# Modulation of a two-layer trunk: formed turned by TensorE alone, instead of by TensorE and VectorE

## The chip, the cores and the metric

One program runs on one core of a Trainium2 chip. The engines are TensorE (PE, with its weight loads shown apart as PEld), VectorE (DVE), ScalarE (ACT), GpSimd (POOL) and SyncE (SP). They run side by side and wait for each other through semaphores. The metric is the device time of one execution in microseconds. Everything is float32.

## The reference, cut to what matters

Two kinds of tokens go through two layers: 128 context tokens (one tile) and 256 latent tokens (two tiles). Each layer has its own weights; the latent tokens use the condition `c`, the context tokens `c_ctx`. Each layer forms six modulation vectors of 1024 from its condition:

```
sh1, sc1, g1, sh2, sc2, g2 = split(silu(cond) @ w_mod + b_mod, 6)     # w_mod: 1024 x 6144 per layer
mix  = token_mixing(x * (1 + sc1) + sh1)          # w_in, four branches, gates, w_out
x    = layer_norm_affine(alpha * x + g1 * mix)
ffn  = peer_ffn(x * (1 + sc2) + sh2)              # 8 heads x 16 experts per token, gathered rows
x    = layer_norm_affine(alpha * x + g2 * ffn)
```

The expert layer chooses 128 experts per token and sums over them: gelu(h . u_e) * gate_e * v_e. The rows u_e and v_e have 1024 elements and are gathered per token from tables in HBM.

## The kernel before

The work is four stages: 0 is the context in layer 0, 1 the latent tokens in layer 0, 2 the context in layer 1, 3 the latent tokens in layer 1. `stage_items` writes a stage's items in order: modulation, normalised rows turned (`hT`), seven slices of the projection (`proj`), norms, gates, attention, mix, layer norm (`ln1`), query products (`pq`), scores (`ps`) and the choice of experts (`topk`). `work` joins the stages and moves some latent projections into stage 0.

Beside that runs a list of expert steps. A step handles two experts of one tile, so a tile has 64 steps. GpSimd fetches the rows of u and v (each 512 KB for 128 tokens), DVE forms the dot products, ACT a diagonal of weights (`wdiag`), and PE adds the row with two matmuls of 512 columns (L694); DVE adds some of the rows itself (L1232). `schedule` deals the steps over the work items in proportion to `cost`, and every engine walks the one resulting list `PROGRAM` in order. A step or an item that waits on an engine therefore holds up all that stands behind it there.

Weights come by SP in slots of 1 MB, two per modulation part or projection slice. Until the scores of stage 0 there are eight slots, three of them `wring` and five in the space of the expert rows (`ring`). After that there are the three of `wring`. SP fetches ahead in the order in which PE uses the slots, as soon as a slot's last reader is done.

The 6144 columns of w_mod are twelve parts of 512. Each layer's result has to lie turned, in `modT[l]`: 48 columns of 128 elements, times two conditions. A part is formed in one of two ways:

- By PE (`mod`, L733): 8 matmuls with the two conditions as weights and 512 moving columns, into 2x512 of PSUM. DVE or ACT copies it out, and four small turns (L745) bring it into `modT`.
- By DVE (`macc`, L1303 and L1306): 16 instructions of 128x512 multiply the weight slots by the condition, one column of it per instruction. Eight matmuls with a column of ones (L748) then sum over the partitions and turn the result.

Parts 0 to 3 of each layer, and 10 and 11 of layer 1, are formed by PE. Parts 4 to 9 are formed by DVE beside the projections of stages 0 and 2, and so are 10 and 11 of layer 0, which stand within the query stage of stage 0 (L942). Parts 10 and 11 hold g2 and are read only when a tile's experts are finished (`fg`).

Of the kernel before, what the change touches and what calls it, by code (L numbers as in the profile page):

```python
# [14 lines left out]
P = 128  # L15
# [169 lines left out]
def mod_stage(l):  # L185

    return CONTEXT[l]


def modt(l, j):  # L190
    return ("modt", mod_stage(l), j, l)


def mod_by_vector(l, j):
    return 4 <= j < (12 if l == 0 else 10)


def mod_items(l, parts):

    out, parts = [], list(parts)  # L200
    for n, j in enumerate(parts):
        if mod_by_vector(l, j):
            out += [("macc", mod_stage(l), j, k, l) for k in range(2)] + [modt(l, j)]
        else:
            out += [("mod", mod_stage(l), j, l)] + ([modt(l, parts[n - 1])] if n else [])
    return out if mod_by_vector(l, parts[-1]) else out + [modt(l, parts[-1])]


def stage_items(m):
# [63 lines left out]
def cost(x):  # L273

    T = len(STAGES[x[1]][1])
    return {"mod": 7, "modt": 1, "macc": 6, "hT": 1, "proj": 7, "norms": 12 * T, "gate": 1.8 * T, "sgu": 1, "tt": 1,
# [78 lines left out]
def evacuator(x):  # L355
# [5 lines left out]
    if kind in ("mod", "modt"):  # L361
        return "v" if x[2] < 10 or mod_by_vector(x[3], x[2]) else "a"
# [8 lines left out]
NO_PSUM = ("begin", "macc", "norms", "outs", "ln1_rows", "ln1", "topk", "step", "fsum", "fin")  # L371
# [18 lines left out]
for _x in WORK:  # L390
# [3 lines left out]
    elif _x[0] == "macc":  # L394
        SLOTS += [("mod", _m, _x[4], _x[2], _x[3])]
# [19 lines left out]
HEAD_LAST = max(n for n, s in enumerate(SLOTS) if s[1] == 0)  # L415
# [9 lines left out]
def last_item(s):  # L425

    m, T = s[1], len(STAGES[s[1]][1])
    if s[0] == "mod":
        return ("modt" if mod_by_vector(s[2], s[3]) else "mod", m, s[3], s[2])
# [34 lines left out]
class Views:  # L464


    def __init__(self, work, words, T, base):
# [48 lines left out]
        else:  # L516
            self.modacc = region(take(1024), 1024).rearrange("p (c n) -> p c n", c=2)
# [31 lines left out]
def build(nc, a, outs):  # L549
    with ExitStack() as ctx:  # L550
# [29 lines left out]
        ones = consts[:, K_ON:K_ON + 1]  # L580
# [11 lines left out]
        def h2_of(t):  # L592
# [10 lines left out]
        macc_ready, xn_ready, norms_ready, new_ready, kb_ready = (  # L603
            sem(n) for n in ("macc_ready", "xn_ready", "norms_ready", "new_ready", "kb_ready"))
# [32 lines left out]
        with nc.Block() as block:  # L637
            @block.sync
            def _(sp):
# [7 lines left out]
                for n, s in enumerate(SLOTS):  # L647
                    if W_BEFORE[n] is not None:
# [3 lines left out]
                        elif before[0] == "mod" and mod_by_vector(before[2], before[3]):  # L652
                            sp.wait_ge(macc_ready, 8 * before[2] + before[3] - 3)
                        else:
                            full(sp, last_item(before))
# [11 lines left out]
            def _(pe):  # L667
# [30 lines left out]
                def expert_work(it):  # L698
# [8 lines left out]
                    elif kind in ("fg", "fl"):  # L707
# [3 lines left out]
                        if kind == "fg":  # L711
                            evacuated(pe, modt(l, 11))
# [6 lines left out]
                for it in PROGRAM:  # L719
# [9 lines left out]
                    if kind == "mod":  # L729
                        out = room(it)  # L730
                        w = [slot(("mod", m, it[3], it[2], k), 4) for k in range(2)]
                        for k in range(KD):
                            last = nc.tensor.matmul(out[0:2, :], silu[:, k, :], w[k // 4][:, k % 4, :], start=(k == 0), stop=(k == KD - 1))  # L733
                        last.then_inc(psum_full, 1)
                    elif kind == "modt":
                        j = it[2]
                        out = room(it)
                        by_vector_ = mod_by_vector(it[3], j)
                        if not by_vector_:
                            evacuated(pe, ("mod", m, j, it[3]))  # L740
                        else:
# [1032 lines left out]
```

## Time and profile before

| | us |
|---|---|
| median of 3 runs (3461.33 to 3470.24) | 3467.64 |
| profiled execution | 3469.5 |
| its span | 3467.7 |
| PE busy | 2605.9 (75%) |
| DVE busy | 2163.4 (62%) |
| POOL busy | 1748.9 (50%) |
| mean granted TensorE clock | 0.877 of full |

The span falls into a head up to about 372 us, in which stage 0 runs without expert rows, then stage 1 beside the experts of the context tile (to about 1040), stage 2 beside those of two latent tiles (to about 2070), stage 3 beside the context tile of layer 1, and from about 2760 on the last two tiles' experts alone. Busy time over the whole span is a mean over these stretches. [...] A float32 matmul leaves two records in the trace, so the counts of PE in the trace are twice those of the program.

### The profile page before, as it was taken

The page shows a single profiled execution, that of the slowest core. Times are in us where ns is not written, and L with a number is a line of the kernel's source. Part 1 is how long each engine was busy: PE and PEld are TensorE (multiplying, and loading weights), DVE is VectorE, ACT ScalarE, POOL GpSimd, SP SyncE. Part 2 cuts the span into 40 slices and gives each one's busy share as a digit, 9 for nine tenths or more (in the row PEclk, how much of TensorE's full clock was granted, in tenths as well). Part 3 has the DMA queues.
Part 4 walks back from the last instruction along what each step waited for, and adds up shares of the span by engine and source line. Part 5 has one row for each costly group of instructions (what it writes and reads, how often), then busy time and mean ns, then how long its engine had stood idle before and what let it go on. Part 6 is the DMA issues. An engine that isn't in the chain of part 4 may idle for free.

```text
span 3467.7 us, 29938 instructions
## 1 busy us (share of the span) xinstructions
PE 2605.9 (75%) x8932; PEld 1488.6 (43%) x8932; DVE 2163.4 (62%) x5368; ACT 719.3 (21%) x1825; POOL 1748.9 (50%) x1540
## 2 busy tenths in 40 slices
PE   7897957889765677567886669898978666666666
PEld 2585535666542223245643224565746322222222
DVE  4524587664678965654448952666665878645554
ACT  1120114441111110033111111254211211111111
POOL 0000275443447864434347863554443677767775
PEclk9898988989978888888898779999989889988888
DMA  7655597877769999977889987887876899999997
GB/s 312 260 201 217 213 348 292 293 257 296 284 247 351 341 352 351 332 278 297 337 336 380 338 307 273 315 307 276 332 262 252 319 348 350 360 356 360 373 369 283
DMA packets 262815, 1071.01 MB, mean 309 GB/s; under 512 B 29824, under 2 KB 30592, under 8 KB 233728
## 3 DMA queue, kind: packets, MB, share of 16 engines
q0 software_dynamic: 221184, 805.40, 63.1%
q1 hardware_dynamic: 38304, 253.14, 19.0%
q10 hardware_dynamic: 3168, 10.55, 0.8%
q8 instruction: 74, 1.21, 0.1%
q14 instruction: 85, 0.70, 0.1%
HBM read 1065.67 MB, written 3.31 MB: 308 GB/s over the span
## 4 chain that ended last, share of the span: by engine, by line
PE 40%; DVE 22%; POOL 14%; issue 11%; DMA 10%; another core or an unknown queue 2%; ACT 1%; SPq 0%; DVEq 0%; ACTq 0%; POOLq 0%
PE psum L783 10%; POOL ring L1656 8%; PE psum L694 8%; PE psum L771 6%; DMA wring<-in_wpack 6%; POOL work L1656 5%; PE psum L942 5%; DVE ring L1209 4%; DVE work L1306 3%; DMA ring<-in_peer_v,experts 2%; PE psum L921 2%; PE psum L733 2%; DVE work L1209 2%; PE psum L805 2%
## 5 line engine op out<-in xcount | busy, mean ns | idle before, releaser
L694 PE MATMUL psum<-ring,wdiag 128*128 128x512 f32 x1772 | 977.0, 692 | 425.7 <-ACT wdiag L988 197.9
L1656 POOL DMA_INDIRECT ring<-in_peer_u,experts x488 | 580.1, 1189 | 997.7 <-DVE dots L1209 454.6
L1656 POOL DMA_INDIRECT ring<-in_peer_v,experts x620 | 680.5, 1098 | 498.7 <-PE psum L694 310.1
L694 PEld LDWEIGHTS psum<-ring,wdiag 128*128 128x128 f32 x1772 | 365.0, 218 | 947.6 <-issue 676.5
L1209 DVE CUSTOM_DVE_ANT_0 work<-work 128x1024 f32<-128x1024 f32 x280 | 337.4, 1223 | 122.1 <-DMA work<-in_peer_u,experts 103.1
L1656 POOL DMA_INDIRECT work<-in_peer_u,experts x280 | 322.0, 1150 | 113.2 <-issue 82.0
L783 PE MATMUL psum<-work,wring 128*128 128x256 f32 (+1 forms) x1760 | 337.7, 351 | 38.9 <-DMA wring<-in_wpack 32.0
L1209 DVE CUSTOM_DVE_ANT_0 ring<-ring,work 128x1024 f32<-128x1024 f32 x232 | 279.4, 1222 | 122.8 <-DMA ring<-in_peer_u,experts 100.8
L1209 DVE CUSTOM_DVE_ANT_0 ring<-ring,h2a 128x1024 f32<-128x1024 f32 x256 | 304.6, 1221 | 57.2 <-DMA ring<-in_peer_u,experts 53.3
L783 PEld LDWEIGHTS psum<-work,wring 128*128 128x128 f32 x1760 | 296.5, 203 | 92.5 <-issue 63.0
L978 ACT ACTIVATE acts<-dots 128x2 f32<-128x2 f32 x384 | 77.7, 203 | 1160.4 <-DVE dots L1209 847.3
L694 PE MATMUL psum<-work,wdiag 128*128 128x512 f32 x444 | 239.7, 678 | 87.6 <-DMA work<-in_peer_v,experts 42.8
L771 PE MATMUL psum<-wring,work 128*128 128x512 f32 (+1 forms) x544 | 235.9, 594 | 80.3 <-DMA wring<-in_wpack 74.9
L1232 DVE SCALAR_TENSOR_TENSOR acc<-ring,wts,acc 128x1024 f32<-128x1024 f32 x171 | 219.1, 1281 | 23.0 <-issue 16.8
L1656 POOL DMA_INDIRECT work<-in_peer_v,experts x148 | 166.2, 1123 | 86.7 <-issue 58.0
L988 ACT ACTIVATE wdiag<-consts,wts 128x128 f32<-128x128 f32 x554 | 198.5, 387 | 12.8 <-remote 6.9
L771 PEld LDWEIGHTS psum<-wring,work 128*128 128x128 f32 x544 | 108.3, 211 | 202.8 <-issue 125.4
L694 PEld LDWEIGHTS psum<-work,wdiag 128*128 128x128 f32 x444 | 92.7, 220 | 232.3 <-issue 157.8
L1617 DVE SCALAR_TENSOR_TENSOR work<-work,psum 128x256 f32<-128x256 f32 (+1 forms) x128 | 44.9, 352 | 195.7 <-PE psum L805 171.4
L942 PE MATMUL psum<-work,wring 128*128 128x256 f32 (+1 forms) x800 | 145.2, 342 | 0.2 <-DMA wring<-in_wpack 0.2
L942 PEld LDWEIGHTS psum<-work,wring 128*128 128x128 f32 x800 | 130.0, 191 | 17.5 <-issue 4.3
L1081 ACT ACTIVATE work<-psum,cols 128x256 f32<-128x256 f32 (+1 forms) x128 | 53.4, 420 | 320.8 <-PE psum L783 297.2
(200 smaller groups left out, 2895.4 us busy)
## 6 DMA issues: line engine op xcount, KB each, us to landing
wring<-in_wpack SPq DMA_DIRECT2D x175, 1024.0 KB
ring<-in_wpack SPq DMA_DIRECT2D x45, 1024.0 KB, 7.1
wring<-in_wpack SPq DMA_DIRECT2D x20, 512.0 KB
ring<-in_peer_v,experts POOLq DMA_INDIRECT x620
ring<-in_peer_u,experts POOLq DMA_INDIRECT x488
work<-in_peer_u,experts POOLq DMA_INDIRECT x280
work<-in_rows ACTq DMA_DIRECT2D x4, 1024.0 KB
wring<-in_wpack SPq DMA_DIRECT2D x3, 896.0 KB
```

The lines of the kernel that those rows point to most:

```text
L694: last = nc.tensor.matmul(psum[:, 6 + q, :], wdiag[:, SUM_NO[e] % SMALL, :], row(V_SLOT[e])[:, 512 * q:512 * (q + 1)], start=(e % KSEL == ...
L733: last = nc.tensor.matmul(out[0:2, :], silu[:, k, :], w[k // 4][:, k % 4, :], start=(k == 0), stop=(k == KD - 1))
L771: last = nc.tensor.matmul(outb[i][:, 0:width], v.hT[:, kk, i * P:(i + 1) * P], w[:, k, 0:width], start=(kk == 0), stop=(kk == KD - 1))
L783: last = nc.tensor.matmul(out[:, 0:N], w[k // 4][:, k % 4, n % 4 * P:(n % 4 + 1) * P], v.hT[:, k, :], start=(k == 0), stop=(k == KD - 1))
L805: last = nc.tensor.matmul(out[:, 0:N], w[:, k, n % 4 * P:(n % 4 + 1) * P], v.outT[b][:, k, :], start=(k == 0), stop=(k == BRANCH_K[b] - 1))
L942: last = nc.tensor.matmul(outb[n][:, 0:N], w[:, k, n * P:(n + 1) * P], v.hT[:, kk, :], start=(kk == 0), stop=(kk == KD - 1))
L978: nc.scalar.activation(acts[:, s:s + PAIR], dots[:, s:s + PAIR], ACT.Gelu).then_inc(gelu_ready, 1)
L988: nc.scalar.activation(wdiag[:, d % SMALL, :], ident, ACT.Identity, scale=wts[:, e % SMALL:e % SMALL + 1])\
L1209: nc.vector.tensor_tensor_reduce(u, u, h2_of(t), 1.0, 0.0, ALU.mult, ALU.add, dots[:, e % SMALL:e % SMALL + 1]).then_inc(dots_ready, 1)
L1232: ins = nc.vector.scalar_tensor_tensor(out=acc[:, :], in0=v_row, scalar=w, in1=acc[:, :], op0=ALU.mult, op1=ALU.add)
L1306: ins = nc.vector.scalar_tensor_tensor(out=v.modacc[:, c, :], in0=w[:, k, :], scalar=s_, in1=v.modacc[:, c, :], op0=ALU.mult, op1=ALU.add)
L1656: pool.indirect_dma_start(row(slot), None, a[table], index).then_inc(got[slot], 16)
```

## The change

Every part of both layers is now one item `mod` by PE, and there is no `macc`, no `modt`, no `modacc` tile. The roles are exchanged: the weight slots are loaded as the stationary operand, 128x128 at a time, and the two conditions move, two columns per matmul. A part is 4 x 8 matmuls into 128x8 of PSUM, which is already turned. DVE adds the bias and writes `modT`.

Parts 0 to 9 keep their places. Parts 10 and 11 of layer 0 go from stage 0's query stage to stage 1, after the latent tokens' first layer norm. The costs in the planner change with it (`mod` 5 instead of 7, and `macc` 6 and `modt` 1 no longer exist).

```diff
-def mod_by_vector(l, j):
-    return 4 <= j < (12 if l == 0 else 10)
+def mod(l, j):
+
+    return ("mod", (2 * l if l or j < 10 else 1), j, l)
...
-        out += mod_items(l, range(4))
+        out += [mod(l, j) for j in range(4)]
     out += [("hT", m, i, q) for i in range(T) for q in range(2)]
     for j in range(7):
         out += [("proj", m, j, i) for i in range(T)]
-        if m in CONTEXT:
-
-            out += ([modt(l, 3 + j)] if j else []) + ([("macc", m, 4 + j, k, l) for k in range(2)] if j < 6 else [])
+        if m in CONTEXT and j < 6:
+            out.append(mod(l, 4 + j))
...
-        out += [("ln1", m, i)] + [("h2T", m, i, q) for q in range(2)]
+        out += [("ln1", m, i)] + ([mod(0, 10), mod(0, 11)] if (m, i) == (1, 0) else []) + [("h2T", m, i, q) for q in range(2)]
...
-        if m in CONTEXT and c == 3:
-            out += mod_items(l, [10]) + mod_items(l, [11])
+        if m == 2 and c == 3:
+            out += [mod(1, 10), mod(1, 11)]
...
                     if kind == "mod":
                         out = room(it)
                         w = [slot(("mod", m, it[3], it[2], k), 4) for k in range(2)]
-                        for k in range(KD):
-                            last = nc.tensor.matmul(out[0:2, :], silu[:, k, :], w[k // 4][:, k % 4, :], start=(k == 0), stop=(k == KD - 1))
-                        last.then_inc(psum_full, 1)
...
                         for n in range(4):
-                            if not by_vector_:
-                                last = nc.tensor.transpose(out[:, 2 * n:2 * n + 2], v.modacc[0:2, j % 2, n * P:(n + 1) * P], ident[0:2, 0:2])
-                            else:
-                                for c in range(2):
-                                    last = nc.tensor.matmul(out[:, 2 * n + c:2 * n + c + 1], v.modacc[:, c, n * P:(n + 1) * P],
-                                                            ones, start=True, stop=True)
+                            for k in range(KD):
+                                last = nc.tensor.matmul(out[:, 2 * n:2 * n + 2], w[k // 4][:, k % 4, n * P:(n + 1) * P], silu[:, k, :],
+                                                        start=(k == 0), stop=(k == KD - 1))
                         last.then_inc(psum_full, 1)
```

The planner's list moves expert steps with the costs. So many steps stand ahead of an item, before and now:

| item | before | now |
|---|---|---|
| first layer norm of stage 1 | 53 | 52 |
| first query product of stage 1 | 57 | 57 |
| begin of stage 2 | 104 | 107 |
| first projection of stage 2 | 108 | 110 |
| norms of stage 2 | 124 | 121 |
| branch outputs of stage 2 (`outs`) | 142 | 140 |
| first query product of stage 2 | 150 | 148 |
| choice of experts in stage 2, first and last | 156, 179 | 154, 179 |
| begin of stage 3 | 196 | 196 |

From the begin of stage 3 on the two lists are alike. In the rows below, L771 is the projection, L756 turns the normalised rows, L748 turns a part by DVE.

PE's order in the head, before, from the turning of the normalised context rows to the gates:

```order
L756 MATMUL psum<-consts,work 128x128 x8
L771 MATMUL psum<-wring,work 128x512 x8
L771 MATMUL psum<-ring,work 128x512 x8
L756 MATMUL psum<-consts,work 128x128 x16
L748 MATMUL psum<-consts,work 128x1 x8
L771 MATMUL psum<-wring,work 128x512 x8
L748 MATMUL psum<-consts,work 128x1 x8
L771 MATMUL psum<-ring,work 128x512 x8
L748 MATMUL psum<-consts,work 128x1 x8
```

The same engine and place now, from the second projection on; L715 is the turning of rows, L730 the projection, L707 the new modulation:

```order
L730 MATMUL psum<-ring,work 128x512 x8
L715 MATMUL psum<-consts,work 128x128 x16
L707 MATMUL psum<-silu,ring 128x2 x32
L730 MATMUL psum<-wring,work 128x512 x8
L707 MATMUL psum<-silu,wring 128x2 x4
L707 MATMUL psum<-silu,ring 128x2 x4
```

Where 8 matmuls of one column stood between two projections, 32 of two columns stand now; where a part's two halves lie in different rings, its rows alternate between them in fours.

PE's order in stage 1, before, from the last mix (L921) to the transposes of the first and the second tile (L756); L694 is the expert rows:

```order
L921 MATMUL psum<-wring,work 128x512 x16
L694 MATMUL psum<-ring,wdiag 128x512 x4
L756 MATMUL psum<-consts,work 128x128 x4
L694 MATMUL psum<-ring,wdiag 128x512 x2
L756 MATMUL psum<-consts,work 128x128 x4
L694 MATMUL psum<-ring,wdiag 128x512 x2
L756 MATMUL psum<-consts,work 128x128 x8
L930 MATMUL psum<-consts,work 128x128 x16
```

The same place now (L880 is the mix, L667 the expert rows, L715 the transposes):

```order
L880 MATMUL psum<-wring,work 128x512 x16
L667 MATMUL psum<-ring,wdiag 128x512 x4
L707 MATMUL psum<-silu,wring 128x2 x32
L667 MATMUL psum<-ring,wdiag 128x512 x2
L707 MATMUL psum<-silu,wring 128x2 x32
L715 MATMUL psum<-consts,work 128x128 x4
L667 MATMUL psum<-ring,wdiag 128x512 x2
L715 MATMUL psum<-consts,work 128x128 x4
```

The two parts stand ahead of the first tile's transposes, with one step's expert rows between them.

## Rows read from the trace of the kernel before

**Rows 1.** The page: busy time of each engine, and the chain by engine.

```profile
PE 2605.9 (75%) x8932; PEld 1488.6 (43%) x8932; DVE 2163.4 (62%) x5368; ACT 719.3 (21%) x1825; POOL 1748.9 (50%) x1540
...
PE 40%; DVE 22%; POOL 14%; issue 11%; DMA 10%; another core or an unknown queue 2%; ACT 1%; SPq 0%; DVEq 0%; ACTq 0%; POOLq 0%
```

**Rows 2.** Busy us per stretch; last PE clock, DMA share, GB/s.

```profile
67.00:136.00 69.00, 54.68 (x193) 33.80 (x193) 54.81 (x95) 5.59 (x13) 0.00 (x0) 0.81 0.68 265
...
910.00:980.00 70.00, 70.00 (x329) 57.33 (x329) 27.90 (x49) 9.44 (x27) 29.55 (x26) 1.00 0.85 325
...
1040.00:1250.00 210.00, 128.21 (x211) 49.28 (x210) 195.23 (x600) 37.19 (x101) 163.10 (x139) 0.81 0.95 346
1250.00:1304.00 54.00, 43.25 (x103) 10.65 (x101) 25.37 (x56) 8.08 (x20) 29.13 (x25) 0.90 0.93 353
1304.00:1480.00 176.00, 109.01 (x292) 51.74 (x292) 111.37 (x197) 13.32 (x47) 78.61 (x66) 0.82 0.91 340
1480.00:1690.00 210.00, 161.05 (x847) 118.75 (x848) 102.81 (x281) 65.68 (x164) 85.24 (x80) 0.85 0.78 297
...
1835.00:2070.00 235.00, 152.18 (x291) 61.12 (x289) 195.97 (x516) 39.27 (x114) 181.27 (x153) 0.81 0.96 351
```

**Rows 3.** Timeline of PE in the head: start, us, line, operation, shape.

```profile
14.45 12.17 PE L733 MATMUL psum<-wring,silu 128*2 128x512 f32 x24 [14.45 <-DMA wring<-in_wpack]
...
37.61 7.03 PE L733 MATMUL psum<-ring,silu 128*2 128x512 f32 x16
...
48.36 8.83 PE L771 MATMUL psum<-wring,work 128*128 128x512 f32 x16 [1.46 <-DVE work L1288]
...
69.27 1.84 PE L748 MATMUL psum<-consts,work 128*128 128x1 f32 x16
...
83.93 9.92 PE L771 MATMUL psum<-ring,work 128*128 128x512 f32 x16
...
96.32 8.81 PE L771 MATMUL psum<-wring,work 128*128 128x512 f32 x16
...
121.85 4.61 PE L771 MATMUL psum<-wring,work 128*128 128x160 f32 x16
132.47 3.55 PE L748 MATMUL psum<-consts,work 128*128 128x1 f32 x16 [6.00 <-DVEq L1311]
135.88 2.06 PE L783 MATMUL psum<-work,wring 128*128 128x128 f32 x8
```

**Rows 4.** Timeline of PE in the query stage of stage 0.

```profile
339.67 3.55 PE L748 MATMUL psum<-consts,work 128*128 128x1 f32 x16 [10.48 <-DVEq L1311]
```

**Rows 5.** Timeline of DVE in the same stage.

```profile
329.31 0.88 DVE L1303 TENSOR_SCALAR work<-wring,silu 128x512 f32<-128x512 f32 x2
330.11 9.36 DVE L1306 SCALAR_TENSOR_TENSOR work<-wring,silu,work 128x512 f32<-128x512 f32 x14
```

**Rows 6.** Short stretches of the head, columns as in rows 2.

```profile
94.50:96.30 1.80, 1.75 (x16) 1.78 (x17) 0.00 (x0) 0.00 (x0) 0.00 (x0) 1.00 0.49 77
...
180.00:185.00 5.00, 4.79 (x35) 4.00 (x33) 3.84 (x20) 2.23 (x11) 0.00 (x0) 1.00 0.85 277
185.20:188.50 3.30, 3.19 (x16) 2.93 (x16) 0.71 (x3) 1.36 (x7) 0.00 (x0) 0.50 0.84 350
...
315.00:318.20 3.20, 0.04 (x1) 0.00 (x0) 3.12 (x7) 0.00 (x0) 0.00 (x0) 1.00 0.65 207
318.30:325.60 7.30, 0.00 (x0) 0.00 (x0) 7.14 (x11) 0.00 (x0) 0.00 (x0) 0.50 0.45 191
```

**Rows 7.** Timeline of PE in stage 1, from the last mix on.

```profile
870.38 3.60 PE L694 MATMUL psum<-ring,wdiag 128*128 128x512 f32 x8
881.89 1.09 PE L756 MATMUL psum<-consts,work 128*128 128x128 f32 x4 [7.91 <-DVE work L1277]
```

**Rows 8.** Waits of PE from 1250 to 1480: total, times, longest.

```profile
PE psum L771 <- DMA wring<-in_wpack: 56.1, 7, 12.5
```

**Rows 9.** DMA from 1250 to 1480 us.

```profile
DMA packets 17561, 78.88 MB, mean 343 GB/s; under 512 B 1951, under 2 KB 1951, under 8 KB 13841
```

More of the change, by code:

```diff
@@ L182, in middle_order @@
         yield from rest
[L185 to L191, printed above, removed]
-def mod_by_vector(l, j):
-    return 4 <= j < (12 if l == 0 else 10)
[L198 to L203, printed above, removed]
-        else:
-            out += [("mod", mod_stage(l), j, l)] + ([modt(l, parts[n - 1])] if n else [])
-    return out if mod_by_vector(l, parts[-1]) else out + [modt(l, parts[-1])]
+def mod(l, j):
+    return ("mod", (2 * l if l or j < 10 else 1), j, l)
 def stage_items(m):
@@ L275, in cost @@
     T = len(STAGES[x[1]][1])
-    return {"mod": 7, "modt": 1, "macc": 6, "hT": 1, "proj": 7, "norms": 12 * T, "gate": 1.8 * T, "sgu": 1, "tt": 1,
+    return {"mod": 5, "hT": 1, "proj": 7, "norms": 12 * T, "gate": 1.8 * T, "sgu": 1, "tt": 1,
             "mq": 2, "kv": 1, "mqt": 1, "mkt": 1, "s": 1.5, "pt": 1, "o": 1, "ot": 1, "br": 0.6 * T, "outs": 8, "gb": 1.5,
@@ L360, in evacuator @@
         return "av"[x[2] % 2]
-    if kind in ("mod", "modt"):
-        return "v" if x[2] < 10 or mod_by_vector(x[3], x[2]) else "a"
+    if kind == "mod":
+        return "a" if x[3] and x[1] == 0 else "v"
     if kind == "tt":
@@ L368, in evacuator @@
     return FIXED_BY[kind]
-NO_PSUM = ("begin", "macc", "norms", "outs", "ln1_rows", "ln1", "topk", "step", "fsum", "fin")
+NO_PSUM = ("begin", "norms", "outs", "ln1_rows", "ln1", "topk", "step", "fsum", "fin")
 ITEMS = [x for x in PROGRAM if x[0] not in NO_PSUM]
@@ L414 @@
 HEAD_SLOTS = W_RING + RINGS * D // W_SLOT
-HEAD_LAST = max(n for n, s in enumerate(SLOTS) if s[1] == 0)
+HEAD_LAST = SLOT_OF["sub", 0]
 W_PLACE, W_USE, W_BEFORE, _last = [], [], [], {}
@@ L428, in last_item @@
     if s[0] == "mod":
[L429 removed]
+        return ("mod", m, s[3], s[2])
     if s[0] == "in":
@@ L602, in build @@
         dve_step = sem("dve_step")
-        macc_ready, xn_ready, norms_ready, new_ready, kb_ready = (
-            sem(n) for n in ("macc_ready", "xn_ready", "norms_ready", "new_ready", "kb_ready"))
+        xn_ready, norms_ready, new_ready, kb_ready = (sem(n) for n in ("xn_ready", "norms_ready", "new_ready", "kb_ready"))
         cols_ready = sem("cols_ready")
@@ L1036, in _ @@
                             shift_scale(it, *((0, 8) if kind == "hT" else (24, 32)))
-                    elif kind == "mod" and it[2] >= 10:
+                    elif kind == "mod" and EVAC_BY[INDEX[it]] == "a":
                         full(act, it)
-                        if it[3]:
-                            full(act, modt(it[3], 9))
-                        taken(nc.scalar.copy(v.modacc[0:2, it[2] % 2, :], bank(it)[0:2, :]))
-                    elif kind == "modt" and EVAC_BY[INDEX[it]] == "a":
-                        full(act, it)
+                        act.wait_ge(cols_ready, DEPTH)
                         j = it[2]
@@ L1290, in shift_scale @@
                     taken(last)
-                def mod_products(m, j, half, l):
-                    v = VIEW[m]
-                    if half == 0:
-                        full(dve, modt(l, j - 1))
-                    n = SLOT_OF[("mod", m, l, j, half)]
-                    dve.wait_ge(w_ready[W_PLACE[n]], 16 * W_USE[n])
-                    w = weights(n, W_SLOT).rearrange("p (k n) -> p k n", k=4)
-                    for k in range(4):
-                        for c in range(2):
-                            s_ = silu[:, 4 * half + k, c:c + 1]
-                            if half == 0 and k == 0:
-                                ins = nc.vector.tensor_scalar(v.modacc[:, c, :], w[:, k, :], s_, None, ALU.mult)
-                            else:
-                                dve.wait_ge(dve_step, steps[0] - 1)
-                                ins = nc.vector.scalar_tensor_tensor(out=v.modacc[:, c, :], in0=w[:, k, :], scalar=s_,
-                                                                     in1=v.modacc[:, c, :], op0=ALU.mult, op1=ALU.add)
-                            step(ins)
-                    if half == 1:
-                        sync()
-                        dve.sem_inc(macc_ready, 1)
                 def rotate(dst, src, t, groups, half, kc, ks, hold):
@@ L1483, in _ @@
                             normalised(m, i, i)
-                    elif kind == "mod" and it[2] < 10:
-                        full(dve, it)
-                        if it[2] > 1:
-                            full(dve, modt(it[3], it[2] - 2))
-                        elif it[3]:
-                            full(dve, modt(0, 11))
-                        taken(nc.vector.tensor_copy(v.modacc[0:2, it[2] % 2, :], bank(it)[0:2, :]))
-                    elif kind == "modt" and EVAC_BY[INDEX[it]] == "v":
+                    elif kind == "mod" and EVAC_BY[INDEX[it]] == "v":
                         j, l_ = it[2:]
```

26 lines of the change are left out of this document (4 added, 22 removed).

## The prediction

> **What bounds the kernel now.** I read the shares of busy time first, then the stages, then the chain of waits. TensorE (PE) is busy 75% of the span, VectorE (DVE) 62%, and the chain that ended last lies 40% on PE and 22% on DVE [rows 1]. So no engine bounds the whole, and each stage has to be read by itself [rows 2]. Four stretches matter.
>
> The head runs until the first experts are chosen, and no expert row is fetched in it. From 67 to 136 us it alternates projection and modulation: PE is busy 54.7 of 69 us, DVE 54.8, DMA 0.68. Here DVE's products set the pace. The gate products begin at 135.88, after the last modulation part [rows 3]. From 315 to 343 PE stands idle but for two turns of 3.55 us, since DVE forms parts 10 and 11 [rows 4, 5].
>
> The latent stage of layer 0 (to about 975 us) ends PE-bound: PE is busy 70.0 of 70 us from 910 to 980.
>
> From 1040 to 2070 us the rows of two latent tiles (256 experts, 1 MB of rows each) are fetched beside stage 2. DMA is busy 0.95, 0.93, 0.91, then only 0.78 in the attention part, and 0.96 at the end [rows 2]. Bytes bound this stretch, with some room in the attention part.
>
> The third latent stage and the tail after it (2070 to 3467) have neither modulation nor moved steps. I carry them over unchanged.
>
> **What the change costs per part.** A modulation part is one slice of 512 of w_mod. A part by PE before is 8 matmuls of 512 columns, 7.03 us at the full clock [rows 3], and four small turns. A part by DVE is 16 instructions: 0.88 us for two and 9.36 for fourteen [rows 5], 10.2 us together, and then 8 turning matmuls of one column: 1.84 us at the full clock, 3.55 at half (16 records, since each fp32 matmul leaves two) [rows 3, 4].
>
> The new form is 32 matmuls per part, each with a fresh 128x128 weight load and 2 moving columns. The trace has no such matmul. The nearest is the turn, with the same load and one column: 1.84/8 = 0.23 us each at the full clock and 3.55/8 = 0.444 at half. The bounds of a part are then 32 x 0.23 = 7.4 us and 32 x 0.444 = 14.2 us. Below 7.4 is excluded, since the load is the same. Evacuation is one DVE add of 8 columns either way, and the 2x512 copies go. DVE loses 14 x 10.2 = 143 us of work, but only in the head is that work what PE waits for.
>
> **Which clock.** The granted clock decides between 7.4 and 14.2, so I looked for stretches in which PE is busy with small matmuls only [rows 6]. From 94.5 to 96.3 PE was busy 1.75 of 1.8 us with a turn, and the projection after it was given half the clock at first and took 8.81 us instead of 7.03 [rows 3]. From 180 to 185 it was busy 4.79 of 5 us with the narrow matmuls of the attention heads, at 1.00, and then was given 0.50. After the last wide matmul at 315.0 the clock fell 3.2 us later. A busy PE with few moving columns is therefore treated like an idle one. I take it that a modulation part keeps the full clock for 3.3 us after a projection, does 3.3/7.4 = 0.45 of its work in it, and the rest at half: 3.3 + 0.55 x 14.2 = 11.1 us. The projection after it starts at half: 9.92 us instead of 7.03, as after turns today [rows 3]. Opening the kernel, the parts run at half throughout, because nothing wide comes before them.
>
> [...]
>
> **Head.**
> - Opening: four parts took from 14.45 to 44.6, 30.1 us. Now 4 x 14.2 = 56.8. With the turns of the normalised rows the first projection begins at 75 instead of 48.4: +27.
> - Six times projection and part: 6 x (9.9 + 11.1) = 126 us; then 2 us of latent transposes and 4.6 for the last, narrow projection [rows 3]. 75 + 132.6 = 207.6 instead of 135.9. So the shift has grown to +72. Weights cost nothing more: 4 MB in 21 us is 200 GB/s, and rows 2 show 265 in this stretch.
> - From the gates to the query stage nothing moves: DVE's norms ran beside gates and latent projection and still do.
> - Parts 10 and 11 leave: PE no longer waits and turns from 315.0 to 343.2 [rows 4, 6], 28.2 us, and the matmuls after them are spared their start at half clock, for which I take the 9.92 - 7.03 = 2.9 us that a projection lost. -31.
> - Head: +72 - 31 = +41.
>
> **Latent stage of layer 0.** The two parts now stand between the last mix and the transposes of the first normalised tile, one expert step between them. PE is free at 874.0 and today waits until 881.9 for DVE's normalisation [rows 7], so 7.9 us of cover. Two parts: 3.3 us at full clock, then 2 - 0.45 = 1.55 parts at 14.2 = 22 us. They end near 899, and the transposes, with the step moved ahead of them left out, come 17 us late less about 1 for the warm transposes: +16. Queued behind: DVE evacuates part 11 before it scales the first tile and before the layer norm of the second, so that second wait does not shrink. From there PE is full to 980, and the first rows of tile 1 wait for the choice after it. Bounds: 0 (all under DVE's work) to 28 - 7.9 = 20.5.
>
> **Stage 2.** Costs of the planner changed, so steps move: 107 instead of 104 of them ahead of this stage, 12 instead of 20 from there to its norms. Before, this is 1250 to 1480, 230 us with 78.9 MB [rows 2, 9]. A step brings 2.1 MB, or 210 us/37 = 5.7 us in the DMA-bound stretch from 1040 to 1250, which holds 37. Afterwards: the same 4 us ahead of the first part; four parts at 14.2 with three steps, 61 us; six times projection 9.9, part 11.1 and 1.6 steps of matmuls at about 2.5, 25 each and thus some 152. Sum 217, 13 less than before, with 8 steps fewer in it. PE spent 56.1 us there waiting for weights [rows 8]; that goes, and PE itself is late next. The eight steps cost 8 x 5.7 = 45 us elsewhere: three ahead (DMA 0.95, full price 17), two or three in the attention part with its room at 0.78 (half price, 7), the rest while the context's experts are chosen (DMA 0.96, 13). Parts 10 and 11 in the query stage add 2 x 2.5. 17 + 7 + 13 + 5 = 42, less 13, is +29. Bounds: 0, if the bytes alone set the end, which are the same; +50, if every part costs 14.2 and the three weight buffers are late too.
>
> **Sum.** The profiled execution took 3469.5 us (span 3467.7), 1.9 over the median of the runs. 3469.5 + 41 + 16 + 29 = 3556; to the median, 3554.
>
> **Rivals.**
> 1. *Stage 2 hides its share.* All as above, but the moved steps fall into idle DMA time: 3554 - 29 = 3525. For it: DMA 0.78 in the attention part. Against: three steps go where DMA is at 0.95.
> 2. *The clock stays full: faster.* [...] Opening 4 x 7.4 = 29.5 (-1), six times 7.03 + 7.4 = 86.6 (gates at 138, +2), parts 10 and 11 gone (-31), latent stage 14.7 - 7.9 = +7, stage 2 DMA-bound (-5): -28, or 3440. Against it stand the three stretches in rows 6.
> 3. *PE stays at half in the projections too.* Then a pair costs 13.9 + 14.2 = 28 instead of 21: +42 in the head and more in stage 2, 3600. For it: the last turn of the head, 3.55 us, and the first gates after it, 2.06 us for eight records, still ran at half [rows 3]. Against: a projection that began at half took 8.81 or 9.92 us and not the 2 x 7.03 of half throughout, so wide matmuls brought the clock back within it.
>
> **Chances.** Forecast 0.52, its own range 3535 to 3580. Rival 1 0.22, rival 2 0.13, rival 3 0.09; something between 1 and 2 (3460 to 3500) 0.04. Range for 8 in 10: 3480 to 3600, which leaves out rival 2 and the tail of rival 3. A change under 0.3% (10 us) can't be told from none here. Faster 0.12, within it 0.03, slower 0.85.
>
> **What would show it.** The modulation line's first 128 matmuls should take some 57 us from 14.45. The first projection should begin near 75, the gates near 208, the first expert fetch 41 us later than before. In the latent stage the parts should take 22 to 28 us between mix and transposes. The granted clock should lie well under 0.8 in the head. If those first matmuls take under 0.3 us each, the clock step is wrong and rival 2 holds. If the begin of the third stage is late only by what head and latent stage lost, rival 1 holds.

## The result and the profile after

The changed kernel takes 3556.61 us (median of 10 runs, 3544.4 to 3570.86), the kernel before 3467.06 (10 runs, 3451.31 to 3477.6). The ratio is 1.0261, interval 1.0237 to 1.0286: slower by 2.6%. The forecast was 3554. Two executions in all the runs below stand apart and enter no ratio: one of e6_rows took 8712.08 us, with a median of 1844 ns for a matmul of the expert rows where e10_rows_again, the same program, has 592, and one of the kernel before, measured beside e9 and e10, took 4408.69 us; what slowed them stays open.

The page of the changed kernel: busy time of each engine, and the chain by engine and by line (L707 is the modulation, L667 the expert rows, L730 the projection, L742 the gates, L901 the query products).

```profile
PE 2793.4 (79%) x10044; PEld 1725.3 (49%) x10044; DVE 2017.1 (57%) x5138; ACT 719.5 (20%) x1817; POOL 1732.5 (49%) x1540
...
PE 44%; issue 18%; DVE 13%; POOL 13%; DMA 9%; another core or an unknown queue 2%; ACT 1%; SPq 0%; ACTq 0%; DVEq 0%; POOLq 0%
POOL ring L1580 8%; PE psum L742 8%; PE psum L707 8%; PE psum L667 8%; PE psum L730 6%; DMA wring<-in_wpack 5%; PE psum L901 5%; POOL work L1580 5%; PE psum L880 2%; DVE ring L1163 2%; PE psum L764 2%; DMA ring<-in_peer_u,experts 1%; DMA ring<-in_peer_v,experts 1%; DVE work L1163 1%
```

Against [rows 1], VectorE lost 146 us of work and TensorE gained 187. VectorE's share of the chain fell from 22% to 13%, and the new modulation line alone is 8% of the chain.

The timeline of PE in the head of the changed kernel (start, us, line, shape; 64 records are one part of 32 matmuls):

```profile
13.90 15.49 PE L707 MATMUL psum<-silu,wring 128*128 128x2 f32 x72 [13.90 <-DMA wring<-in_wpack]
...
39.49 29.15 PE L707 MATMUL psum<-silu,ring 128*128 128x2 f32 x136
...
71.92 8.85 PE L730 MATMUL psum<-wring,work 128*128 128x512 f32 x16 [1.46 <-DVE work L1242]
...
103.86 13.65 PE L707 MATMUL psum<-silu,ring 128*128 128x2 f32 x64
117.37 10.00 PE L730 MATMUL psum<-wring,work 128*128 128x512 f32 x16
...
147.83 11.22 PE L707 MATMUL psum<-silu,ring 128*128 128x2 f32 x64
...
200.41 4.61 PE L730 MATMUL psum<-wring,work 128*128 128x160 f32 x16
204.82 1.20 PE L742 MATMUL psum<-work,wring 128*128 128x128 f32 x8
```

The opening four parts take until 68.6 us, where [rows 3] have the old form done at 44.6. All of it runs at the rate of 29.15/136 = 0.214 us per record (the first 72 at 15.49/72 = 0.215). The part at 103.86, for which the trace has a granted clock of 0.50, has the same rate, 13.65/64 = 0.213; at 1.00 eight records take 0.89 us (last section), or 0.111 each. The weight loads agree: 333 ns each (mean) until 68.6 us, as from 104.5 to 117.3 at 0.50, against 192 from 81.0 to 83.9 at 1.00. So this is the half clock, 0.50, and rate and loads have to tell it: the trace has no record of the granted clock before 75.4 us, and a stretch there, as from 40 to 68, shows 1.00 for want of a record. After that PE is busy almost without a gap and still slow. The third column from the end, the granted clock, shows it in stretches of the changed kernel (columns: PE, PEld, DVE, ACT, POOL busy; granted clock, DMA share, GB/s):

```profile
72.00:205.00 133.00, 129.56 (x513) 97.74 (x514) 8.54 (x25) 8.51 (x17) 0.00 (x0) 0.69 0.49 182
...
1040.00:1250.00 210.00, 131.31 (x252) 52.14 (x252) 195.34 (x586) 39.21 (x101) 153.18 (x128) 0.79 0.87 315
1250.00:1480.00 230.00, 190.01 (x679) 128.08 (x679) 91.78 (x232) 24.05 (x65) 99.48 (x91) 0.72 0.84 314
```

PE is busy 129.6 of 133 us in the head at a mean clock of 0.69; [rows 2] have 0.81 for the shorter stretch before. VectorE, busy 54.8 of 69 us there before, now does 8.5 of 133. In stage 2 the granted clock falls from 0.84 to 0.72 and the DMA share from 0.91 to 0.84, against this stretch of the kernel before:

```profile
1250.00:1480.00 230.00, 152.26 (x394) 62.39 (x392) 136.75 (x252) 21.40 (x67) 107.74 (x90) 0.84 0.91 343
```

The next table follows the loss through the program. A mark is the start of the first matmul of its kind in a stage, except "mix", which is the end of the last. Each column is the shift against the kernel before, in us, read from PE's timelines of one profiled execution each. "Gating" is the `sgu` item of a stage, "turned" the first transposes of normalised rows, and "tile 0 summed" the end of the context tile's experts in layer 0.

| kernel | gating, stage 0 | scores, stage 0 | mix, stage 1 | query, stage 1 | tile 0 summed | rows turned, stage 2 | gating, stage 2 | scores, stage 2 | begin, stage 3 | last tile |
|---|---|---|---|---|---|---|---|---|---|---|
| before, at | 159 | 368 | 871 | 906 | 1026 | 1306 | 1517 | 1831 | 2074 | 3453 |
| changed | +66.7 | +36.4 | +17.9 | +43.9 | +41.5 | +69.9 | +50.3 | +69.7 | +88.0 | +86.4 |
| e1_wide | +0.9 | -29.6 | -41.3 | -28.4 | -30.9 | -7.9 | -57.6 | -51.0 | -35.2 | -28.1 |
| e2_back | +61.3 | +56.7 | +51.9 | +51.9 | +49.5 | +82.6 | +62.0 | +77.0 | +86.0 | +80.4 |
| e3_steps | +71.7 | +41.3 | +35.6 | +61.9 | +61.9 | +78.3 | +88.4 | +95.3 | +95.2 | +91.3 |
| e4_move | +0.8 | -30.0 | -42.6 | -16.3 | -16.2 | -12.0 | -9.9 | -12.4 | -13.6 | -18.9 |
| e5_layer0 | +1.9 | -28.2 | -43.1 | -30.1 | -32.5 | +3.1 | -18.3 | -1.8 | +13.0 | +5.2 |
| e7_late | +3.9 | -26.2 | -42.0 | -35.7 | -31.9 | -14.0 | -63.8 | -57.3 | -43.5 | -41.3 |
| e8_deal | +0.4 | +0.6 | -15.1 | -9.6 | -9.6 | -9.5 | -9.8 | -12.6 | -12.1 | -21.9 |
| e10_rows_again | +5.6 | -10.4 | -15.2 | -12.9 | -15.2 | +1.8 | -40.6 | -52.2 | -41.4 | -52.7 |
| e9_both | +5.2 | -27.1 | -40.9 | -34.8 | -31.2 | -12.3 | -55.2 | -70.3 | -64.2 | -66.7 |

The changed kernel loses 36 us in the head, wins 18 back before the mix of stage 1, loses 26 between mix and query products, and 44 in stage 2. From the begin of stage 3 on nothing changes.

That last stretch also says how far a mark can be trusted. All these programs have the same list there, and yet between the last two columns single profiles shift by -11.3 (e10_rows_again) to +7.1 us (e1_wide). A difference of a few us between two rows of the table may be chance. The profiled execution can also lie off its kernel's median: e8_deal's by -17, e3_steps's by -13, e2_back's by -11 and e1_wide's by +8 us.

### The profile page after: what moved, and what is told of

Its sections match the earlier page's. It is cut to its first block, busy times and chain, and to the rows that moved or that the text cites. A ratio compares the mean times of both kernels' runs of the same rounds, so it can differ in the third digit from the quotient of the medians.

```text
span 3554.2 us, 31870 instructions
## 1 busy us (share of the span) xinstructions
PE 2793.4 (79%) x10044; PEld 1725.3 (49%) x10044; DVE 2017.1 (57%) x5138; ACT 719.5 (20%) x1817; POOL 1732.5 (49%) x1540
## 4 chain that ended last, share of the span: by engine, by line
PE 44%; issue 18%; DVE 13%; POOL 13%; DMA 9%; another core or an unknown queue 2%; ACT 1%; SPq 0%; ACTq 0%; DVEq 0%; POOLq 0%
POOL ring L1580 8%; PE psum L742 8%; PE psum L707 8%; PE psum L667 8%; PE psum L730 6%; DMA wring<-in_wpack 5%; PE psum L901 5%; POOL work L1580 5%; PE psum L880 2%; DVE ring L1163 2%; PE psum L764 2%; DMA ring<-in_peer_u,experts 1%; DMA ring<-in_peer_v,experts 1%; DVE work L1163 1%
## 5 line engine op out<-in xcount | busy, mean ns | idle before, releaser
L667 PE MATMUL psum<-ring,wdiag 128*128 128x512 f32 x1772 | 992.9, 701 | 424.7 <-DMA ring<-in_peer_v,experts 181.1
L667 PEld LDWEIGHTS psum<-ring,wdiag 128*128 128x128 f32 x1772 | 367.4, 220 | 950.9 <-issue 648.3
L742 PE MATMUL psum<-work,wring 128*128 128x256 f32 (+1 forms) x1760 | 332.3, 348 | 36.5 <-DMA wring<-in_wpack 34.4
L1580 POOL DMA_INDIRECT work<-in_peer_u,experts x280 | 303.0, 1082 | 95.5 <-issue 83.5
L742 PEld LDWEIGHTS psum<-work,wring 128*128 128x128 f32 x1760 | 293.0, 201 | 86.4 <-issue 58.2
L667 PE MATMUL psum<-work,wdiag 128*128 128x512 f32 x444 | 252.9, 712 | 95.8 <-ACT wdiag L947 42.1
L707 PE MATMUL psum<-silu,wring 128*128 128x2 f32 x1088 | 202.7, 322 | 40.3 <-DMA wring<-in_wpack 40.3
L730 PE MATMUL psum<-wring,work 128*128 128x512 f32 (+1 forms) x544 | 228.5, 581 | 4.4 <-DVE work L1242 4.4
L707 PEld LDWEIGHTS psum<-silu,wring 128*128 128x128 f32 x1088 | 202.3, 291 | 53.2 <-issue 53.2
L667 PEld LDWEIGHTS psum<-work,wdiag 128*128 128x128 f32 x444 | 97.7, 232 | 249.1 <-issue 171.9
L730 PEld LDWEIGHTS psum<-wring,work 128*128 128x128 f32 x544 | 107.5, 209 | 121.1 <-issue 115.7
```

What stands on the lines that cost most here:

```text
L667: last = nc.tensor.matmul(psum[:, 6 + q, :], wdiag[:, SUM_NO[e] % SMALL, :], row(V_SLOT[e])[:, 512 * q:512 * (q + 1)], start=(e % KSEL == ...
L707: last = nc.tensor.matmul(out[:, 2 * n:2 * n + 2], w[k // 4][:, k % 4, n * P:(n + 1) * P], silu[:, k, :], start=(k == 0), stop=(k == KD - 1))
L730: last = nc.tensor.matmul(outb[i][:, 0:width], v.hT[:, kk, i * P:(i + 1) * P], w[:, k, 0:width], start=(kk == 0), stop=(kk == KD - 1))
L742: last = nc.tensor.matmul(out[:, 0:N], w[k // 4][:, k % 4, n % 4 * P:(n % 4 + 1) * P], v.hT[:, k, :], start=(k == 0), stop=(k == KD - 1))
L1580: pool.indirect_dma_start(row(slot), None, a[table], index).then_inc(got[slot], 16)
```

## The experiments

Each time stands beside the kernel before, measured together with it: 3464.35 for e1 to e4, 3470.72 for e5 to e8, 3468.73 for e9 and e10 (3465.89 without the execution of 4408.69). Between groups compare the ratios and not the times.

**e1_wide: only the number of moving columns.** The same 32 weight loads, but 128 columns move.

```diff
-                                last = nc.tensor.matmul(out[:, 2 * n:2 * n + 2], w[k // 4][:, k % 4, n * P:(n + 1) * P], silu[:, k, :],
+                                last = nc.tensor.matmul(out[:, n * P:(n + 1) * P].rearrange("p (r c) -> p r c", c=2),
+                                                        w[k // 4][:, k % 4, n * P:(n + 1) * P], spread(silu[:, k, :].unsqueeze(1), 1, 64),
                                                         start=(k == 0), stop=(k == KD - 1))
```

(VectorE reads the same eight result columns out of the wider result.)

> The changed kernel, but each modulation matmul moves the two conditions 64 times over: 128 columns instead of 2, same 32 weight loads per part, same result columns read. Clock theory: with columns moving PE keeps the full clock, so a part costs about 7.4 us instead of 11 to 14. The opening four parts take about 33 us instead of 54.6, six pairs of projection and part 14.4 instead of 20.6 each (-37), parts 10 and 11 about -10, stage 2 -10 to -30: 3465 us (3440 to 3485), and the granted clock in the head near 1.0. Rival, the weight loads are slow in themselves: 3556 or more, parts still 11 to 14 us, since more columns can't help a load.

Measured: 3433.04 us, ratio 0.9899 (0.9865 to 0.9932). Sixty-four times the multiplications make the kernel 3.5% faster than the changed one, and 1.0% faster than the one before. That is 32 us below what I expected, and below the range. By the marks the miss lies in stage 2: from tile 0's sum to the begin of stage 3 it gains 4 us where the changed kernel loses 46.5, a gain of 50 where I had put 10 to 30. The head of e1_wide, timeline of PE and the stretch:

```profile
73.82 7.31 PE L707 MATMUL psum<-silu,ring 128*128 128x128 f32 x64
80.97 7.03 PE L731 MATMUL psum<-wring,work 128*128 128x512 f32 x16
...
101.85 7.31 PE L707 MATMUL psum<-silu,ring 128*128 128x128 f32 x64
...
72.00:205.00 133.00, 129.94 (x826) 104.00 (x827) 21.57 (x87) 24.54 (x67) 0.00 (x0) 0.97 0.63 234
```

A part takes 7.31 us where it took 11.2 to 13.7, and the projection after it 7.03 where it took 8.6 to 10. The granted clock is 0.97. The weight loads themselves show it, since they are the same in both. Weight loads of the modulation line, ns at least, median and at most, first of the changed kernel:

```profile
L707 PEld LDWEIGHTS psum<-silu,ring x448: 190/333/338, 29.2 to 200.1; 128*128 128x128 f32 x150
```

and of e1_wide:

```profile
L707 PEld LDWEIGHTS psum<-silu,ring x448: 190/191/193, 24.3 to 136.8; 128*128 128x128 f32 x150
```

The rival falls. The same loads take 333 ns beside 2 moving columns and 191 beside 128, so they are not slow in themselves.

**e2_back: the move undone,** in the new form.

```diff
-    return ("mod", (2 * l if l or j < 10 else 1), j, l)
+    return ("mod", 2 * l, j, l)
...
-        if m == 2 and c == 3:
-            out += [mod(1, 10), mod(1, 11)]
+        if m in CONTEXT and c == 3:
+            out += [mod(l, 10), mod(l, 11)]
```

(and nothing behind `ln1` in stage 1.)

> The changed kernel with parts 10 and 11 of layer 0 back in stage 0's query stage, in the new form. Theory: the head gets 25 us longer (11 + 14), the stretch between mix and query products of stage 1 gets 26 us shorter, sum 3556 (3545 to 3565): the move by itself brings nothing once both forms run on PE. Rival, the move is what pays: it is 15 to 25 us slower, 3575. Other rival, the move is what costs because of the weight wait and the delay it brings: 3535.

Measured: 3560.74, ratio 1.0286 (1.0261 to 1.031), against 1.0261 (1.0237 to 1.0286) of the changed kernel. As the theory said, the move by itself brings nothing that these runs can tell. The scores of stage 0 come 20 us later, and the stretch from mix to query products is 26 us shorter (+51.9 to +51.9). But the 13 us that separate the changed kernel from this one before the mix (-18.5 against -4.8) belong to neither; they come with the dealing, as e8_deal shows below.

**e3_steps: the expert steps where they stood before.**

```diff
-    return {"mod": 5, "hT": 1, "proj": 7,
+    mod = 0 if x[1] == 1 else 13 if x[0] == "mod" and 4 <= x[2] < 10 else 8
+    return {"mod": mod, "hT": 1, "proj": 7,
```

> The changed kernel with the planner's costs for modulation set so that the expert steps stand where they stood before (104 ahead of stage 2, 20 from there to its norms). Theory: PE's own time is what costs in stage 2, so begin of stage 2 comes 17 us earlier, its modulation takes some 30 us longer, and the sum is 3550 (3540 to 3560). Rival, the moved steps are the loss: 3525.

Measured: 3574.52, ratio 1.0318 (1.0301 to 1.0335), above the changed kernel's interval and 15 us above the expected range, so neither the theory's time nor the rival's came. The new dealing as a whole isn't a loss but a gain of some 18 us by the medians, though only 6 by the two profiled executions. The marks say where. At the mix it is 18 us behind the changed kernel, which I had not expected, and still 8 at the turned rows of stage 2. Beside the projections of that stage it falls back by 30 as expected (+78.3 to +88.4, against +69.9 to +50.3), and from the gating on it catches up by 31 (+88.4 to +95.2, against +50.3 to +88.0). From tile 0's sum to the begin of stage 3 it loses 33 us where the changed kernel loses 46.5. So PE's own time is the greater part of the loss in stage 2, and the moved steps are some 13 us of it, little more than the marks can tell.

**e4_move: the kernel before with only the move,** the two parts in the new form.

```diff
 def modt(l, j):
+    if l == 0 and j >= 10:
+        return ("modn", 1, j, 0)
...
-        out += [("ln1", m, i)] + [("h2T"
+        out += [("ln1", m, i)] + ([modt(0, 10), modt(0, 11)] if (m, i) == (1, 0) else []) + [("h2T"
```

(`modn` is the new form and costs 5 in the planner, as `mod` does in the changed kernel; 10 and 11 leave stage 0.)

> The kernel before with only the move done: parts 10 and 11 of layer 0 stand in stage 1 and are formed by PE in the new form; parts 4 to 9 stay with VectorE, the others with PE in the old form. Theory: head -31, stage 1 between mix and query products +26: 3462 (3450 to 3470). Rival, the stretch after the mix hides most of it: 3440.

Measured: 3451.57, ratio 0.9957 (0.994 to 0.9974). Head -30.0 and mix to query +26.3, both within 1 us of what was worked out. The time is 10 us better than expected, within the range, and the marks put that ahead of the mix (-30.0 to -42.6).

**e5_layer0: wide columns in layer 0 only.**

```diff
+                                rep_ = 1 if it[3] else 64
+                                last = nc.tensor.matmul(out[:, n * P:n * P + 2 * rep_].rearrange("p (r c) -> p r c", c=2),
...
```

> The changed kernel with 128 moving columns in the modulation of layer 0 only; layer 1 keeps 2 columns. Clock theory, with the stages as the traces of the first four runs show them: the last mark before the choice in stage 1 is reached 28 us earlier than in the kernel before, as with wide columns everywhere, and stage 2 then loses the 44 us that the changed kernel loses there: 3464 + 16 = 3480 (3470 to 3490). Rival, the loss in stage 2 only appears because that stage began late: 3440.

Measured: 3473.3, ratio 1.0005 (0.9988 to 1.0022). The marks reach -32.5 with tile 0 and go to +13.0 at the begin of stage 3: 45 us lost in stage 2, where the changed kernel lost 46.5 from the same mark. e1_wide, with the same steps and 128 columns in layer 1 too, gains 4 there. So that loss is of the two-column parts of layer 1 and has nothing to do with the late start.

**e6_rows and e10_rows_again: all by PE in the old form.** The kernel before, and VectorE forms no part.

```diff
-    return 4 <= j < (12 if l == 0 else 10)
+    return False
...
-            out += ([modt(l, 3 + j)] if j else []) + ([("macc", m, 4 + j, k, l) for k in range(2)] if j < 6 else [])
+            out += ([modt(l, 3 + j)] if j else []) + ([("mod", m, 4 + j, l)] if j < 6 else [])
...
```

(The planner's list moves a little with it: 105 steps ahead of stage 2 instead of 104, 122 ahead of its norms instead of 124. No run separates this from the form.)

> The kernel before with all parts formed by PE in its old form (8 matmuls of 512 columns and four small turns) and none by VectorE; parts 10 and 11 of layer 0 stay in stage 0. Theory, PE time and clock alone decide: opening as before, six pairs at 7.03 + 7.4 instead of 12.4 (+12), the query stage loses 28 us of waits and gets 2 x 7.4 (-16), stage 2 as with wide columns: 3464 - 4 - 5 = 3455 (3440 to 3470). Rival, the hop through DVE's copy back into PE costs a wait in each pair: 3475.

Measured: 3419.46, ratio 0.9849 (0.9833 to 0.9866), the ratio from four executions of 3417.65 to 3420.52. It is 36 us better than expected and outside the range. I had given stage 2 no more than the wide form's 4 to 5 us; the trace of the same program, e10_rows_again, has 26 there.

> The same program as e6_rows (all parts by PE in the old form), for its trace, since the profiled execution of the first was far out of line with its four others. Theory: 3419 (3412 to 3427); the head some 5 to 10 us shorter than in the kernel before (pairs +2 each, query stage -16 to -20), and stage 2 gives the rest, since 8 wide matmuls cost 7 us of PE at the full clock and VectorE is free. Rival, the head gives all of it.

Measured: 3421.57 (two executions), ratio 0.988 (0.9838 to 0.9922). Timeline of PE in its head (L733 a part, L745 its four turns, L771 the projection):

```profile
76.59 7.14 PE L733 MATMUL psum<-ring,silu 128*2 128x512 f32 x16
83.66 7.13 PE L771 MATMUL psum<-wring,work 128*128 128x512 f32 x16
90.73 0.41 PE L745 MATMUL psum<-consts,work 2*128 2x2 f32 x4
```

The hop through VectorE's copy hides behind the projection, because the turns stand one item behind. The head is 10.4 us shorter, as expected, and stage 2 gives another 26 (-15.2 to -41.4). The rival that the head gives all falls.

**e7_late: the two parts where PE idles.** e1_wide with parts 10 and 11 of layer 0 behind the first group of chosen experts, steps as in e1_wide.

```diff
-        out += [("ln1", m, i)] + ([mod(0, 10), mod(0, 11)] if (m, i) == (1, 0) else []) + [("h2T"
+        out += [("ln1", m, i)] + [("h2T"
...
+    if m == 1:
+        at_ = out.index(("topk", 1, 0, 0, 14)) + 1
+        out[at_:at_] = [mod(0, 10), mod(0, 11)]
```

> The kernel with 128 moving columns, and parts 10 and 11 of layer 0 moved once more: behind the first group of experts chosen in stage 1, where PE idles, instead of ahead of the transposes. Steps dealt as with wide columns. Theory: the 13 us that they cost after the mix go, PE has them done before DVE gets there: 3433 - 12 = 3421 (3412 to 3430). Rival, the chosen experts' rows need the DMA there, or ACT and DVE run late, and nothing is gained: 3433.

Measured: 3422.36, ratio 0.9852 (0.9831 to 0.9873); the time is as expected. But the interval still touches that of e1_wide (0.9865 to 0.9932), so the gain over e1_wide is not shown by the times. By the marks 7 of the 13 us come at the query products (-35.7 instead of -28.4) and are still there at the begin of stage 3 (-43.5 instead of -35.2). With tile 0's sum they are gone for a moment (-31.9, -30.9), since the second part waits for its weights and the expert rows stand behind it (timeline of PE, L712 the modulation, L672 the expert rows):

```profile
944.43 7.31 PE L712 MATMUL psum<-silu,wring 128*128 128x128 f32 x64
956.77 9.84 PE L712 MATMUL psum<-silu,wring 128*128 128x128 f32 x64 [5.03 <-DMA wring<-in_wpack]
966.44 3.60 PE L672 MATMUL psum<-ring,wdiag 128*128 128x512 f32 x8
```

**e8_deal: one step dealt later, nothing else.**

```diff
+    if x == ("ln1", 1, 0):
+        return 19
```

> The kernel before; only the planner believes that the first layer norm of stage 1 costs 19 instead of 9, so one expert step fewer stands ahead of that stage's gating and layer norm, and it is caught up behind. Theory: this dealing alone gives the 10 to 13 us that stage 1 gained ahead of the mix in the changed kernel: mix 11 us earlier. After it the step is made up in the layer norm's idle time: 3464 - 8 = 3456 (3450 to 3462). Rival, what stage 1 gained came from the head's other end: no change, 3464.

Measured: 3464.73 against 3470.72, ratio 0.998 (0.9965 to 0.9995): 6 us less by the medians where 8 were expected. The mix of stage 1 comes 15.1 us earlier (11 expected) and the query products 9.6. The table's -21.9 at the end is not the kernel's gain, since this profiled execution lies 17 us below the median. The changed kernel, e1, e4, e5, e7 and e9 have the same dealing ahead of that mix (20 steps ahead of the gating of stage 1 instead of 21, 52 instead of 53 ahead of the layer norm); e2, e3 and e10 don't. From the scores of stage 0 to the mix the first group gains 11.7 to 18.5 us and the second 4.8 to 5.7, so some 10 us are the dealing's. In the changed kernel it comes from the costs of two items that were inserted, and no one meant it.

**e9_both: the gains put together.** e10's form, with e7's place and wide form for the two parts, and e8's dealing.

```diff
 def mod_by_vector(l, j):
-    return 4 <= j < (12 if l == 0 else 10)
+    return False
...
+        at_ = out.index(("topk", 1, 0, 0, 14)) + 1
+        out[at_:at_] = [modt(0, 10), modt(0, 11)]
```

> All parts by PE in the old form, except parts 10 and 11 of layer 0, which stand behind the first group of experts chosen in stage 1, in the turned form with 128 moving columns; one step later dealt as in e8_deal. Theory: the gains are of different stages and add: e6_rows 3419, less 15 for the two parts in the head and 6 for the dealing: 3400 (3390 to 3410). Rival, stage 2's bytes take back what comes earlier, as they did with wide columns: 3415.

Measured: 3408.72, ratio 0.9846 (0.9807 to 0.9885), within the range but 9 us above what the gains would add up to. It is the lowest median, but its interval covers those of e6_rows and e7_late, so the three can't be put in order. What it had over e10 with tile 0's sum (-31.2 against -15.2) is kept to the end (-66.7 against -52.7). Stage 2 of e9_both, stretches:

```profile
1040.00:1250.00 210.00, 127.94 (x216) 47.79 (x214) 196.40 (x580) 42.06 (x108) 164.63 (x136) 0.81 0.95 347
1250.00:1480.00 230.00, 198.04 (x574) 77.63 (x575) 83.11 (x180) 31.05 (x87) 106.36 (x77) 0.94 0.88 342
1480.00:1690.00 210.00, 173.69 (x910) 121.97 (x909) 109.00 (x282) 66.72 (x167) 108.62 (x99) 0.93 0.93 361
```

Its attention part moves 361 GB/s where [rows 2] have 297. That is the room at 0.78 which the prediction counted on, taken; the changed kernel left it (0.79 and 298 GB/s from 1480 to 1690).

## Why the prediction was right, point by point

- **The clock.** The step that decided the sign held, in size too. Four opening parts took 54.8 us (56.8 expected); the six beside projections took 8.9, 13.7, 10.9, 11.2, 11.2 and 11.5, a mean of 11.2 (11.1 expected); the projections after them 8.6 to 10.0 (9.9 expected) instead of 7.03. e1_wide shows the cause, since it changed nothing but the columns. Rival 2 holds no longer, and rival 3 neither: each of the five wide projections after a part began at a granted clock of 0.50 and had 1.00 from 92.5, 123.3, 143.7, 164.2 and 184.7 us to its end; only the narrow one, from 200.4 to 205.0, had 0.50 throughout. In the kernel before, the projection after the turn of [rows 6] had 0.54 from 96.3 to 100.0 and 1.00 from 100.0 to 105.1. PE was busy 129.6 of 133 us by the records of the trace, at a mean of 0.69; busy in this sense did not bring it the full clock.
- **Head.** Gates at 204.8 (207.6 expected). Parts 10 and 11 gave 67.5 - 36.3 = 31 us, as expected. Head +36.4 instead of +41. Three of the 5 us are the opening, with the first projection at 71.9 instead of 75. From there to the gates it took 132.9 us, where I had 132.6; projections a little shorter than 9.9 made up for a wait of 3.4 us at the latent transposes, which I had left out. The rest came back behind the gates (+68.9 there, +66.7 at the gating).
- **Latent stage.** Here two errors cancelled. I had +16. From mix to query products it was +26. I had PE done with both parts 25 us after it came free; it took 36. Of the 11 us, 5.7 are waits for weights, which I left out: parts 10 and 11 need both halves before they begin, and three buffers don't hold them. Another 3.8 are the expert rows between the parts, and 1.2 the parts themselves. Timeline of PE of the changed kernel at that place:

```profile
888.29 3.60 PE L667 MATMUL psum<-ring,wdiag 128*128 128x512 f32 x8
893.42 12.70 PE L707 MATMUL psum<-silu,wring 128*128 128x2 f32 x64 [1.52 <-DMA wring<-in_wpack]
905.98 3.76 PE L667 MATMUL psum<-ring,wdiag 128*128 128x512 f32 x4
913.97 13.79 PE L707 MATMUL psum<-silu,wring 128*128 128x2 f32 x64 [4.23 <-DMA wring<-in_wpack]
927.61 1.09 PE L715 MATMUL psum<-consts,work 128*128 128x128 f32 x4
...
942.22 1.94 PE L715 MATMUL psum<-consts,work 128*128 128x128 f32 x8 [7.87 <-DVE work L1231]
```

 Two waits of 1.5 and 4.2 us, and the second part, behind the longer one, at half throughout (13.8 us, granted clock 0.50 from 913.97 to 927.7). The wait for VectorE of [rows 7], 7.9 us, is gone from the first transposes, and the second one stays (10.4 us before, 7.9 now). Ahead of the mix 18.5 us came back that I had not looked for. I had the table that showed 52 steps for 53 and took only stage 2's numbers from it; e8_deal puts 10 to 15 us on it, and the rest comes without it too (4.8 us in e2_back). Net +7.5 instead of +16.
- **Stage 2.** +46.5 from tile 0's sum to the begin of stage 3, instead of +29. Ahead of the first part +13.5 (17 expected). From there to the end of the last projection it took 232 us (1309 to 1541), where the kernel before took 234 (1254 to 1488): -2, and I had -13. The six parts beside projections took 9.6 to 12.8, a mean of 11.4 (11.1 expected), and the four opening ones only 45 us together (56.8 expected). So the parts were not too cheap. What I put at nothing are PE's waits for weights there, and two more lines of the changed kernel show one of 8.6 us and their sum up to 1536 us:

```profile
1326.13 13.79 PE L707 MATMUL psum<-silu,wring 128*128 128x2 f32 x64 [8.57 <-DMA wring<-in_wpack]
...
PE psum L707 <- DMA wring<-in_wpack: 17.8, 6, 8.6
```

 The waits of 56.1 us [rows 8] didn't vanish but shrank to 17.8. The window of rows 8, and with it my 230 us, also ended too early, for in the kernel before the second half of the last projection waits once more behind it:

```profile
1485.32 2.50 PE L771 MATMUL psum<-wring,work 128*128 128x160 f32 x8 [13.73 <-DMA wring<-in_wpack]
```

 To the gating it was another -3. The rest was +38 to the begin of stage 3, with 25 expected; e3_steps, with the steps where they stood, has +7 there, so 31 of the 38 are the moved steps. I had also read the table of steps wrongly: from the begin of stage 2 to its norms stand 14 of them (107 to 121) and not 12, so six steps leave that stretch and not eight. In short, two terms were mis-sized: the stretch of modulation and projections by 11 us, and the steps behind it by 13, and by more for six steps than for eight. Rival 1, that stage 2 hides its share, falls with e5_layer0: two-column parts in layer 1 alone cost 45 us.
- **Sum.** 36.4 + 7.5 + 44.1 = 88.0 at the begin of stage 3, and nothing after it: +86.5 by the profiled spans (3554.2 against 3467.7), where my terms add up to +86. The sum is nearer than its terms: +5 too much in the head, +8 too much in stage 1, 15 to 17 too little in stage 2. What the forecast got right is the mechanism, the head and the order of size; that the sum came within 3 us is luck, since errors of 5 to 17 us in the terms cancelled. (Rival 2's own terms put the gates at about 140 us, not 138, which decides nothing.)

## What to carry to other kernels

Before work moves from another engine to TensorE, read what the move does to its clock: here a form with fresh weights and few moving columns made itself slow (11.2 us a part instead of 7.3) and the wide matmuls behind it too (8.6 to 10.0 us instead of 7.0), with a granted clock of 0.69 in the head instead of 0.97. Padding the moving side (e1_wide, 128 instead of 2; nothing between was tried) cost next to nothing here: 7.3 us a part against the 7.1 worked out below for 2 columns at 1.00. Exchanging the operands so that the long side moves (e6_rows and e10_rows_again: 8 matmuls of 512 columns, 7.14 us, plus a small turn of 0.41 behind the next item) was as good here and needed no padding. And when a planner deals work by costs, compare the dealing in every stage, not only in the one that the change is about: one expert step fewer ahead of a stage's gating was worth some 10 us at the next marks and 6 us of the whole time here (e8_deal).

## What the runs showed of the hardware

The weight loads of the modulation line (128x128) in the changed kernel took 192 ns (mean) from 81.0 to 83.9 us, where the granted clock was 1.00, and 333 from 104.5 to 117.3, where it was 0.50. With a load for each matmul, 2 moving columns took about as much PE time as 128: 7.31 us for 32 matmuls with 128 columns (e1_wide from 73.8 to 81.1, granted clock 1.00); with 2 columns (changed kernel) groups of four began 0.89 us apart from 81.41 to 84.98, at 1.00 too, so 7.1 for 32 by estimate.
